# Earlier key and query loads, earlier first splits, and two weight splits moved behind the first squares, in a one-core transformer block

**Profile.** The page is one execution under the profiler, slowest core; times in us unless marked ns, Lnnn a source line. Parts: engine busy times, 40 slices in busy tenths (PEclk is TensorE's granted clock), DMA queues, the critical chain, the costliest instruction groups (busy, mean ns, idle before and its releaser), DMA issues.

```text
span 2015.7 us, 37361 instructions
## 1 busy us (share of the span) xinstructions
PE 1917.9 (95%) x12508; PEld 1744.2 (87%) x12508; DVE 1319.5 (65%) x1751; ACT 754.9 (37%) x1495; POOL 1076.7 (53%) x1010
## 2 busy tenths in 40 slices
PE   7899999999999999999989999989999999999997
PEld 6899999999899988999989987777777777778875
DVE  5867767667566768343389871286677676666676
ACT  5433333333222335222267662253333333322232
POOL 4455655555455645444477761345655655555560
PEclk9999999999999999999999999999999999989998
DMA  3234434345877411333332221014344344597742
GB/s 127 62 128 141 159 124 155 121 163 191 300 244 242 144 42 59 110 100 110 100 90 75 63 62 54 21 32 141 130 153 148 129 141 137 181 328 239 248 139 94
DMA packets 244611, 273.56 MB, mean 136 GB/s; under 512 B 12976, under 2 KB 176816, under 8 KB 244544
## 3 DMA queue, kind: packets, MB, share of 16 engines
q1 hardware_dynamic: 244544, 272.69, 40.9%
HBM read 179.58 MB, written 93.06 MB: 135 GB/s over the span
## 4 chain that ended last, share of the span: by engine, by line
PE 50%; issue 21%; POOL 12%; DVE 9%; DMA 3%; ACT 2%; POOLq 0%; DVEq 0%; SPq 0%; ACTq 0%
PE psum L1815 16%; PE psum L1817 15%; PE psum L1816 15%; POOL arena L699 9%; DVE scratch L1447 2%; POOL scratch L774 2%; PE psum L1842 2%; DMA arena<-pairs 1%; PE psum L2046 1%; DVE scratch L1398 1%; DVE scratch L1401 1%; DVE arena L1672 1%; DVE scratch L1536 1%; ACT scratch L1025 1%; DVE scratch L1781 1%
## 5 line engine op out<-in xcount | busy, mean ns | idle before, releaser
L1815 PE MATMUL psum<-arena 128*128 128x260 f32 (+3 forms) x3908 | 1249.5, 320 | 62.2 <-DVE scratch L1398 24.7
L1817 PE MATMUL psum<-arena 128*128 128x260 f32 (+3 forms) x3908 | 1229.9, 315 | 0.0
L1816 PE MATMUL psum<-arena 128*128 128x260 f32 (+3 forms) x3908 | 1227.5, 314 | 0.0
L1815 PEld LDWEIGHTS psum<-arena 128*128 128x128 f32 x3908 | 740.0, 189 | 128.2 <-issue 51.1
L1816 PEld LDWEIGHTS psum<-arena 128*128 128x128 f32 x3908 | 739.2, 189 | 45.9 <-issue 3.6
L1817 PEld LDWEIGHTS psum<-arena 128*128 128x128 f32 x3908 | 739.8, 189 | 44.3
L699 POOL TENSOR_TENSOR arena<-scratch,arena 128x512 fp32r<-128x512 f32 x365 | 498.3, 1387 | 461.7 <-ACT arena L939 461.7
L1401 DVE TENSOR_TENSOR scratch<-scratch 128x512 f32<-128x512 f32 x200 | 253.8, 1269 | 145.2 <-POOL arena L699 137.8
L939 ACT ACTIVATE arena<-scratch 128x512 fp32r<-128x512 f32 x371 | 215.2, 622 | 272.7 <-DVE scratch L1401 113.4
L1398 DVE TENSOR_TENSOR scratch<-scratch,psum 128x520 f32<-128x520 f32 (+1 forms) x265 | 182.3, 688 | 199.8 <-PE psum L1817 158.7
L791 POOL TENSOR_TENSOR arena<-scratch,arena 128x256 fp32r<-128x256 f32 x280 | 213.3, 782 | 176.4 <-ACT arena L1145 176.4
(11 more groups left out here) (93 smaller groups left out, 1309.1 us busy)
## 6 DMA issues: line engine op xcount, KB each, us to landing
scratch<-w_in_dram SPq DMA_DIRECT2D x88, 512.0 KB, 4.9
pairs<-scratch SPq DMA_DIRECT2D x140, 260.0 KB, 2.9
arena<-pairs SPq DMA_DIRECT2D x35, 1040.0 KB, 8.6
pairs<-scratch SPq DMA_DIRECT2D x140, 256.0 KB, 2.8
arena<-pairs SPq DMA_DIRECT2D x35, 1024.0 KB, 8.6
scratch<-w_out_dram SPq DMA_DIRECT2D x80, 256.0 KB, 3.1
qkv<-scratch SPq DMA_DIRECT2D x48, 260.0 KB, 2.1
scratch<-w_qkv_dram SPq DMA_DIRECT2D x24, 512.0 KB, 4.6
```

Source lines behind the costliest of these rows:

```text
L1815: nc.tensor.matmul(dst, wh, xh, start=start, stop=False, skip_group_check=True)
L1816: nc.tensor.matmul(dst, wh, xl, start=False, stop=False, skip_group_check=True)
L1817: return nc.tensor.matmul(dst, wl, xh, start=False, stop=stop, skip_group_check=True)
```

**Starting point.**

- time, median of 3 runs: 2017.67 us (2013.29 to 2017.9)
- the profiled execution's own time: 2017.63 us
- its span: 2015.7 us
- PE busy: 1917.9 us (95%)
- VectorE busy: 1319.5 us (65%)
- GpSimd busy: 1076.7 us (53%)
- ScalarE busy: 754.9 us (37%)
- chain that ended last: PE, issue, GpSimd, VectorE, DMA, ScalarE: 50%, 21%, 12%, 9%, 3%, 2%

**Computes.**

```python
h = h + 0.5 * swiglu_ffn(rmsnorm(h, ffn1_norm[0]), ffn1_w_in[0], ffn1_w_out[0])
u = rmsnorm(h, mix_norm[0])
y = stick_breaking_attention(u, sb_w_qkv[0], sb_w_o[0], valid)
h = h + y
h = h + 0.5 * swiglu_ffn(rmsnorm(h, ffn2_norm[0]), ffn2_w_in[0], ffn2_w_out[0])
h = rmsnorm(h, final_norm)

# stick_breaking_attention, per head and block of 128 queries:
q, k, v = jnp.split(u @ w_qkv, 3, axis=-1)
z = jnp.einsum('bhqd,bhkd->bhqk', q, k)            # q scaled by SB_DIM ** -0.5
log_keep = jnp.where(before, jax.nn.log_sigmoid(-z), 0.0)
# w[t, s] = sigmoid(z_ts) * prod of sigmoid(-z_tj) for s < j < t
out = w @ v                                        # heads side by side, then @ w_o
```

**Modification.** SP loads the keys of head 1 right after it has issued the last QKV store, ahead of the values of head 0, and the queries of head 1 behind them; in the loop the keys and queries of head `hd + 1` go ahead of the values of head `hd`. On ACT the four splits of head 0 move into the last QKV unit, behind the split of its last weight and ahead of the copy `first_out`; the wait for the unit's first product that stood ahead of them goes, since in the new place the unit's fourth product has been waited for. The splits of output weights 6 and 7 move from before the squares to behind the first and the second square. `split` on ACT only moves up in the file.

```diff
             load_k(0)
             load_q(0)
             store_qkv(UNITS[QKV] - 1)
+            load_k(1)
             sp_eng.wait_ge(ffns[QKV]["stored"], 64 * BLOCKS[QKV])
             load_v(0)
-            with sp_eng.Fori(1, HEADS) as hd:
-                load_k(hd)
-                load_q(hd)
+            load_q(1)
+            with sp_eng.Fori(1, HEADS - 1) as hd:
+                load_k(hd + 1)
+                load_q(hd + 1)
                 load_v(hd)
+            load_v(HEADS - 1)
             for dt in range(KT):
                 load_wo(dt)
...
                     product_over(u, 3)
                     weight_hi(n, 6)
+                    if last:
+
+                        for part_of in (("k", 0), ("k", 1), ("q", 0), ("q", 1)):
+                            split(*part_of, 0, 0)
                     first_out(u)
...
-
-            act.wait_ge(ffns[QKV]["used"], PRODUCTS * (UNITS[QKV] - 1) + 1)
             nc.scalar.preload_act_table(ACT.Sigmoid)
-            for part_of in (("k", 0), ("k", 1), ("q", 0), ("q", 1)):
-                split(*part_of, 0, 0)
             head(0, 0, first=True)
...
-            for dt in range(2, KT):
+            for dt in range(2, 6):
                 split_wo(dt)
 
             def h_ready_2(c, kt):
 
                 act.wait_ge(o_added, O_ORDER.index((1 - c, kt)) + 1)
+                if c == 0 and kt in (1, 2):
+
+                    split_wo(kt + 5)
```

More of the change, by code:

```diff
@@ L874, in _, with split @@
         def _(act):
+            def split(name, part, hd, j):
+                dst, src, half, loaded, count, hi = ((k[j], raw_k, TOKENS // 2, k_loaded, 32, k_hi) if name == "k" else
+                                                     (q[j], raw_q, FRAMES // 2, q_loaded, 16, q_hi))
+                cols = slice(part * half, (part + 1) * half)
+                act.wait_ge(loaded, count * (hd + 1))
+                nc.scalar.activation(dst[:, 0, cols], src[:, cols], ACT.Copy).then_inc(hi, 1)
             def take_high(c):
@@ L1174, in _ @@
             units(QKV)
[L1176 to L1182, removed]
             def split_wo(dt):
```

**After the run.** The kernel needs nearly the same time, 0.45% less.

The changed kernel takes 2007.51 us (median of 9 runs, 2002.33 to 2010.67). The kernel before takes 2013.70 us (median of 9 runs, 2012.1 to 2020.12). The ratio is 0.9955, with a 95% interval of 0.9944 to 0.9966: about 9 us, or 0.45%, faster. The medians by themselves are only 6.2 us apart (0.9969, just outside that interval). Single runs of one kernel spread over about 8 us, so the text goes by the ratio and by differences inside the traces.

A forecast was written before the change was run, and what follows sets the result against it. PE is busy 95% of the time, so time taken out of its two seams should reach the end: 4.4 + 3.2 + 1.2 = 8.8 us, from 2017.67 to 2008.9. Predicted 2009 us, range 2005 to 2013.5.

The forecast's parts named there:

- the time that the sum started from: Whole kernel: the time before the change, taken as 2017.67 us, from which 8.8 us were subtracted to reach 2008.9.
- the term for the clock: Second seam, 27 us behind the pause: granted clock 0.94, a 1.6 us deficit, of which 1.2 us should go.
- The main cause at the first seam: Into head 0: head 1's keys issued behind the last QKV store, their split moving from 1016.86 to about 1012.5, gain 4.4 us.
- The early splits: Into head 0: PE begins about 1.3 us earlier, first scan about 2 us; contained in the 4.4 us, not added.
- The second seam: Output products: two weight splits moved behind the squares give 3.2 us for PE's pause, plus 1.2 us of clock.
- PE's pause for the first square: Output products: PE stood 3.21 us for the first square; with it made long before PE asks, 3.2 us gained.
- The strongest way against it: First seam loses 3 us as head 0's values become the gate, second gives little: 2019 us; chance of slower 0.03.
- the later heads: Attention heads after the first seam: no split waited for a load, so the new order gives nothing there.

**Why the prediction was right in its mechanism and off in its base and two sizes.**

The change made the kernel about 9 us faster (ratio 0.9955), and nearly all of it comes from two waits. At the first seam, where the QKV projection hands over to attention head 0, the keys of head 1 were issued 3.8 us sooner and head 0 stood still less (3.9 us in the traces; 4.0 us by the ratio with this part alone). At the second, in the output products behind the last head, the first square no longer comes behind two weight splits, so that PE's pause of 3.21 us and the slow clock behind it went (5.0 us in the traces; 5.2 us by the ratio with this part alone).

**The steps that failed** are the time that the sum started from and the term for the clock. The forecast took 8.8 us (4.4 at the first seam, 3.2 for the pause and 1.2 for the slow clock behind it at the second) from 2017.67 us, where nine runs put the kernel before at 2013.70 us; the ratio 0.9955 of that is 2004.6 us, below the 2005 at which the stated range began. The slow clock was put at 1.2 us and gave back 1.8 us in the traces of this change.

- **The main cause at the first seam was foreseen.** The forecast said that the flight of head 1's keys (the time from issue to landing) gates head 0, and that issuing them right behind the last QKV store gives the whole gain there. With the new order of loads alone the kernel took 0.9980 of the time before (0.9970 to 0.9989), about 4.0 us. In the trace of the whole change the stretch from the last QKV combination to the first output group fell from 196.85 to 192.98 us, 3.9 us, as the keys were issued 1.58 instead of 5.42 us after the combination. With the keys issued ahead of the last store as well, the stretch fell further, to 190.50 us, so it is the place in the queue that counts.

- **That gain was put at 4.4 us and read as 3.9.** The forecast put the split of the keys 5.65 us after the last combination (1012.5 against 1006.85); it came 6.05 us after it. The flight was as assumed (4.5 us), but the last piece of the keys was issued 1.58 us after the combination, and not at about 1.15, since it goes out behind the last store and the first piece of the keys. Also 1008 + 4.6 is 1012.6 and not 1012.5. The split itself moved by 3.96 us. The difference of half a microsecond is smaller than what one trace of this stretch is good to: it was 195.16 us in a kernel that left it as it was, and 196.85 in the kernel before.

- **The early splits were rightly counted as contained and not added.** The forecast let the earlier start of head 0 vanish in the wait for the keys. The splits brought the first score 1.4 us and the first scan 2.2 us forward, nearly as forecast (1.3 and 2). Alone they took 1.0003 of the time before (0.9992 to 1.0013), with ScalarE waiting 5.97 us for the keys instead of 3.93. The change without them took 0.9956, with them 0.9955. A start that comes sooner ahead of a gate that stays only makes the wait longer. It is partly luck that nothing is seen of them in the whole change: without them the keys have landed when ScalarE comes to the split, 5.99 us after the combination, and with them ScalarE waits for the keys until 6.05. The intervals leave room for 2 us or so either way.

- **The second seam gave more than was claimed, 5.0 instead of 4.4 us.** The forecast added 3.2 us for PE's pause for the first square and 1.2 us for the slow clock behind it. With the two weight splits behind the first squares alone, the stretch from the first output group to the last addition fell from 105.04 to 99.98 us and the kernel took 0.9974 of the time before (0.9962 to 0.9985). The term that was mis-sized is the clock: the 27 us behind the pause had a granted clock of 0.94, a deficit of 1.6 us at full clock; all of it came back, not three quarters, since the clock was 1.00 throughout afterwards. So this seam is the larger half of the gain: 3.2 us of pause and about 1.8 us behind it. Neither number is fixed: in two more executions of the same code the pause was 3.99 and 3.81 us and the clock behind it cost 1.9 and 3.1 us.

- **The clock at the first seam was put at nothing, without a reason.** In the 4 us in which PE resumed there the granted clock was 0.57 in the kernel before (a deficit of 1.7 us at full clock), and it is still 0.57 in the kernel after, so it took nothing from the forecast difference. With the loads alone, where PE finds no pause at the gate, it stays at 1.00 and the stretch is 192.25 us, no longer than the 192.98 of the whole change although head 0 starts 1.4 us later; no run separates the clock's part in that. The Trainium skill says in "TensorE: Matmul & The Clock Gate", Part 1, that the throttled state is the default and activity releases it. The traces agree: in each of the seven executions the granted clock was 1.00, its upper level (2.4 GHz), over the 10 us of work ahead of the last combination, and around the two seams it came down to its lower one (0.50, 1.2 GHz) only in or behind a pause. Which pause brings it on they do not show: one of 2.2 us, ahead of PE's first score, left the clock at 1.00 in three executions and was followed by 4 us at 0.50 in a fourth.

- **The base was too high.** The forecast took 8.8 us from 2017.67 us, the median of three runs, two of which were at 2017.7 and 2017.9 and one at 2013.29. Nine runs put the kernel before at 2013.70 us. From there the same 8.8 us lead to 2004.9 us, just below the range given, while the measured 2007.51 us lies inside it; the difference of the two medians is 6.2 us, and the ratio, 0.9955, corresponds to 9.1 us. So the near agreement of 2009 and 2007.51 is luck: the start was 4.0 us too high, and the median of the kernel after happens to lie 2.9 us above what the ratio makes of 2013.70. It is the difference that the traces bear out: 3.9 + 5.0 = 8.9 us at the two seams.

- **The strongest way against it did not happen.** The forecast feared that head 0's loads would come late in the last unit and that head 0's values would become the gate. Head 0's keys and queries did not hold up the last unit: the four splits ran from 994.10 to 996.29 us without a wait, and the output copy behind them started at 996.38. Head 0's values became the gate only when the keys of head 1 were loaded still earlier, ahead of the last store: PE then waited 1.18 us for the values, and the kernel took 0.9950 of the time before (0.9937 to 0.9963), not distinguishable from the change as made.

- **In the later heads the new order of loads gives nothing that can be seen.** Of the 32 splits of keys and queries in the kernel before, one waited for a load, the first of head 1. No kernel had the new order in the loop alone, so this rests on the traces.

**What to carry to other kernels.**

At a seam, follow each wait to the one that ends last and move only what feeds that one: three small reorderings were made here, and the two that fed the last gate (the issue of head 1's keys, 4.0 us, and the first square, 5.0 us) gave all of the 9 us that can be seen, while the earlier start ahead of the gate gave nothing that can be seen. It has a worth only once the gate moves: with the keys loaded ahead of the last store, which the early start allows, the stretch into the first output group was the shortest of all (190.50 us), though the time did not differ beyond its interval. The Trainium skill puts the earlier issue as a rule in "DMA: Bandwidth & Descriptors", Rules for kernel authors: issue the transfer early, compute, and wait late; the trace agrees, as the wait fell from 3.93 to 2.13 us with the issue behind the last store and to nothing with the issue ahead of it. Count a pause of PE with the slow clock behind it, and where nothing else will make PE pause there, count the deficit in full; here it was 1.8 us in one execution, 1.9 and 3.1 in two others.

For gains of half a per cent, forecast and judge the difference and not the absolute time: two profiled executions were 15.0 us apart, of which 6.1 us lay in code that had not changed.

**What the runs showed of the hardware that was not expected.**

- The flight of the same load varied between executions. From the issue of the last piece of head 1's keys to the split that waited for it passed 4.6 us in the kernel before, 4.5 with the whole change, 5.1 with the early splits alone and 3.3 with the late weight splits alone, which don't touch it. Why is open; no run took the other traffic away.

- The same short pause of PE did and did not bring the slow clock. Ahead of the first score of head 0 PE paused 2.2 us in four kernels; the granted clock stayed at 1.00 behind it in the kernel before, with the loads alone and without the early splits, and was 0.50 over 4 us behind it with the late weight splits alone. A pause of 2.01 us at the wait for head 1's keys was followed by 4 us at 0.57, just as one of 3.81 us was, and one of 1.18 us for head 0's values by 1.00. So a shorter pause is no sure way to a shorter slow stretch.

- The run to run spread of one kernel goes roughly with its mean granted clock. Of the nine runs of the kernel after, the fastest (2002.33 us) had 0.993 and the slowest (2010.67 us) 0.988; that is 0.5% of clock for 0.4% of time.
